# Block choices added to the attention scores by four 32-row products per group

**Profile.** The page is one execution under the profiler, slowest core; times in us unless marked ns, Lnnn a source line. Parts: engine busy times, 40 slices in busy tenths (PEclk is TensorE's granted clock), DMA queues, the critical chain, the costliest instruction groups (busy, mean ns, idle before and its releaser), DMA issues.

```text
span 2176.5 us, 42365 instructions; the slowest of 8 cores (2149.8 to 2176.5 us)
## 1 busy us (share of the span) xinstructions
PE 1991.2 (91%) x13132; PEld 948.2 (44%) x13132; DVE 1034.9 (48%) x1870; ACT 845.3 (39%) x1277; POOL 687.3 (32%) x657
## 2 busy tenths in 40 slices
PE   1787998999999999999988899989999999999997
PEld 1233444544444444444443345444444444444443
DVE  2466764443255434343556876543425533443343
ACT  2565454556553111111334554546565411111110
POOL 1566300100024444344444640010102343334334
PEclk9999999999999999999999999999999999999999
DMA  9684631010144444553561026010102431212112
GB/s 173 179 114 68 90 68 49 2 40 2 40 84 87 76 63 76 49 88 59 117 110 51 20 42 115 2 50 2 40 2 61 105 58 20 52 27 46 33 68 88
DMA packets 40434, 136.94 MB, mean 63 GB/s; under 512 B 8356, under 2 KB 8484, under 8 KB 33060
## 3 DMA queue, kind: packets, MB, share of 16 engines
q0 software_dynamic: 21936, 85.11, 25.3%
q1 hardware_dynamic: 18292, 49.13, 7.2%
HBM read 202.00 MB, written 17.32 MB: 101 GB/s over the span
## 4 chain that ended last, share of the span: by engine, by line
PE 79%; DMA 7%; DVE 5%; issue 4%; POOL 2%; ACT 2%; DVEq 0%; SPq 0%; another core or an unknown queue 0%; POOLq 0%; ACTq 0%
PE PS L1014 20%; PE PS L1006 19%; PE PS L979 10%; PE PS L987 5%; PE PS L996 4%; PE PS L871 4%; PE PS L945 4%; PE PS L923 3%; PE PS L891 2%; PE PS L919 2%; DMA SB<-w_ada 2%; DMA SB<-w_kvq 2%; PE PS L858 1%; DVE SB L1228 1%; DVE SB L1218 1%
## 5 line engine op out<-in xcount | busy, mean ns | idle before, releaser
L1427 POOL TENSOR_TENSOR SB<-SB 128x512 f32<-128x512 f32 x320 | 407.0, 1273 | 1112.1 <-DVE SB L1347 1020.5
L1006 PE MATMUL PS<-SB 128*128 128x512 bf16 x2048 | 488.3, 383 | 7.6 <-DVE SB L1211 7.3
L1014 PE MATMUL PS<-SB 128*128 128x512 bf16 x2048 | 481.9, 379 | 2.0 <-DVE SB L1353 1.8
L1112 ACT ACTIVATE SB<-PS 128x512 f32<-128x512 f32 x256 | 152.6, 597 | 684.7 <-PE PS L1006 684.7
L1101 ACT ACTIVATE SB<-PS 128x1024 bf16<-128x1024 f32 (+3 forms) x382 | 329.4, 914 | 171.7 <-PE PS L923 107.1
L1353 DVE SCALAR_TENSOR_TENSOR SB<-PS,SB 128x512 bf16<-128x512 f32 x256 | 176.9, 691 | 419.6 <-ACT SB L1112 419.6
L1014 PEld LDWEIGHTS PS<-SB 128*128 128x128 bf16 x2048 | 200.1, 98 | 245.0 <-issue 5.9
L1347 DVE TENSOR_TENSOR SB<-PS,SB 128x512 f32<-128x512 f32 x320 | 220.5, 690 | 177.6 <-PE PS L1014 107.4
L1006 PEld LDWEIGHTS PS<-SB 128*128 128x128 bf16 x2048 | 197.7, 98 | 241.0 <-issue 15.0
L979 PE MATMUL PS<-SB 128*128 128x512 bf16 x1024 | 242.1, 379 | 8.7 <-DVE SB L1337 6.1
L871 PE MATMUL PS<-SB 128*128 128x512 bf16 x808 | 217.6, 394 | 8.9 <-ACT SB L1071 7.2
(11 more groups left out here) (106 smaller groups left out, 1636.7 us busy)
## 6 DMA issues: line engine op xcount, KB each, us to landing
SB<-x SPq DMA_DIRECT2D x32, 512.0 KB, 7.2
SB<-w_up POOLq DMA_DIRECT2D x16, 1024.0 KB, 9.3
SB<-w_down POOLq DMA_DIRECT2D x16, 1024.0 KB, 9.5
SB<-w_ada POOLq DMA_DIRECT2D x24, 512.0 KB, 15.8
SB<-w_ada POOLq DMA_DIRECT2D x48, 256.0 KB, 4.4
SB<-w_kvq POOLq DMA_DIRECT2D x8, 1024.0 KB, 16.3
SB<-w_gate POOLq DMA_DIRECT2D x8, 1024.0 KB, 10.5
xsp<-SB SPq DMA_DIRECT2D x16, 512.0 KB, 3.4
```

Source lines behind the costliest of these rows:

```text
L1006: ins = e.matmul(ps(it.t.b, 512), w[:, k, fc:fc + 128], h[:, k], start=k == 0, stop=k == 7)
L1014: ins = e.matmul(ps(it.t.b, 512), u[:, f, it.tq * 128:(it.tq + 1) * 128], w[:, f], start=f == 0, stop=f == 7)
L1427: e.tensor_tensor(out=xh, in0=xh, in1=yt(it.n), op=ALU.add).then_inc(sem['xadd'], 1)
```

**Old kernel.**

| | before |
|---|---|
| median of 3 runs | 2175.33 us |
| profiled execution | 2178.14 us |
| span of its slowest core | 2176.5 us |
| TensorE busy | 1991.2 us (91%) |
| VectorE busy | 1034.9 us (48%) |
| ScalarE busy | 845.3 us (39%) |
| GpSimd busy | 687.3 us (32%) |
| TensorE share of the chain that ended last | 79% |

**Reference program.**

```python
gate = jnp.einsum('bhsd,bhnd->bhsn', qh, k_mean)          # queries x 8 block means
gate = jnp.where(past[None, None], gate, NEG_INF)
_, sel = lax.top_k(gate, 3)
...
s_sel = jnp.einsum('bhqd,bhqtld->bhqtl', qc, kg) * scale   # keys of the chosen blocks
s_own = jnp.einsum('bhqd,bhld->bhql', qc, k_own) * scale   # own block, causal
p = jax.nn.softmax(jnp.concatenate([s_sel, s_own], axis=-1), axis=-1)
out = einsum(p_sel, vg) + einsum(p_own, v_own)
```

**Change tried.** The block rows are laid out so that 32 rows hold 4 heads with 8 blocks each, four times over: each of the two products per head and both steps of a group read their own 32 partitions. There are now two such tiles per quarter (heads 0 to 3 and heads 4 to 7). TensorE issues the four block products of a group (two steps, two heads) first, after waiting for the banks of both steps, and then the four score products. The preparation on VectorE writes four copies instead of two, and TensorE turns eight tiles instead of four, four times in the kernel.

```diff
-        biasq = bf(TR + 4320, 4, 2, 8, 8)
-        biasT = [bf(TR + 5344 + i * 1024, 512) for i in range(2)]
+        biasq = bf(CMP + 2048, 8, 4, 4, 8)
+        biasT = [[bf(o, 512) for o in (TR + 4320, TR + 5344)], [bf(o, 512) for o in (TR + 6368, S0 + 23552)]]
...
                 elif it.k == 'att_qk':
                     A = QA(it.s)
                     e.wait_ge(sem['qkd'], 52 * (it.l + 1))
+                    if it.kind == 'mb' and it.steps[0]['bias']:
+
+                        if it.steps[0]['c'] == 0 and it.steps[0]['p'] == 0:
+                            e.wait_ge(sem['bt'], it.l * 2 + it.s - 1)
+                        for i, s_ in enumerate(it.steps):
+                            need(e, s_['t'])
+                        for i, s_ in enumerate(it.steps):
+                            p, q0 = s_['p'], s_['q0']
+                            bt = biasT[it.s % 2][p // 2]
+                            for hf in range(2):
+                                r0 = 64 * i + 32 * hf
+                                r = r0 + (2 * p + hf) % 4 * 8 + s_['c'] // 2
+                                one = identb[r0:r0 + 32, r:r + 1].to_broadcast([32, 128])
+                                e.matmul(ps(s_['t'].b + hf, 512)[:, q0:512], one, bt[r0:r0 + 32, q0:512], start=True, stop=False)
                     for s_ in it.steps:
-                        need(e, s_['t'])
+                        if it.kind == 'sw' or not s_['bias']:
+                            need(e, s_['t'])
...
-                            if s_['bias']:
-                                bt = biasT[it.s % 2]
-                                if s_['c'] == 0 and p == 0:
-                                    e.wait_ge(sem['bt'], it.l * 2 + it.s - 1)
-                                for hf in range(2):
-                                    r = hf * 64 + (2 * p + hf) * 8 + s_['c'] // 2
-                                    one = identb[hf * 64:(hf + 1) * 64, r:r + 1].to_broadcast([64, 128])
-                                    e.matmul(ps(b + hf, 512)[:, q0:512], one, bt[hf * 64:(hf + 1) * 64, q0:512], start=True,
-                                             stop=False)
                             for hf in range(2):
                                 r = slice(hf * 64, (hf + 1) * 64)
                                 ins = e.matmul(ps(b + hf, 512)[:, q0:512], kT[r, p, ks], A[r, 4 + p, q0:512],
...
                 elif it.k == 'gb2':
-                    o = psh(it.t.b, 4, 128)
-                    for t in range(4):
-                        ins = e.transpose(o[:, t], biasq[:, t].rearrange('p a b c -> p (a b c)'), identb)
+                    o = psh(it.t.b, 2, 4, 128)
+                    for h in range(2):
+                        for t in range(4):
+
+                            ins = e.transpose(o[:, h, t], biasq[:, 2 * t + h].rearrange('p a b c -> p (a b c)'), identb)
...
-                    for dd in range(2):
-                        b_ = biasq[:, 2 * t:2 * t + 2, dd]
-                        e.tensor_scalar(out=b_[:, :, :, 0:nb], in0=rk.rearrange('p (a b) c -> p a b c', a=2), scalar1=NEG,
+                    for dd in range(4):
+                        b_ = biasq[:, 4 * t:4 * t + 4, dd]
+                        e.tensor_scalar(out=b_[:, :, :, 0:nb], in0=rk.rearrange('p (a b) c -> p a b c', a=4), scalar1=NEG,
                                         scalar2=None, op0=ALU.mult)
                         ins = e.memset(b_[:, :, :, nb:nb + 1], 0.0)
...
-                    e.tensor_copy(out=biasT[it.s % 2], in_=psh(it.t.b, 512)).then_inc(sem['bt'], 1)
+                    for h in range(2):
+                        ins = e.tensor_copy(out=biasT[it.s % 2][h], in_=psh(it.t.b, 2, 512)[:, h])
+                    ins.then_inc(sem['bt'], 1)
```

**Estimate beforehand.** The prediction took TensorE to be the bound where the change acts. It summed -21 us (slots) + 9 (row changes) + 4 (new waits) = -8 us, giving 2167 us, with a range of 2152 to 2183 us.

**Effect.** New time over old: 1.0043, so close to no change.

The kernel takes 2185.49 us (median; 2175.33 us before). The ratio is 1.0043, with a 95% interval from 1.0027 to 1.0059: slower by some 9 us, and outside the range of the prediction. (Some executions are disturbed, as the one of 2490.59 us among the five of the kernel after, in which four cores show a granted clock of 0.81 for 0.98 on the others; they are left out of every ratio here, but not of the medians in us.)

What follows compares the result with a forecast made beforehand.

Steps and rivals of the forecast that it cites:

- TensorE as the bound of the attention's second half: Last two quarters of each layer's attention: TensorE's products follow almost without gaps; ScalarE waits more for scores than they for it.
- Four 32-row products run together and save a slot of 0.22 us: Block products, 96 groups of four: each group loses one 0.22 us slot, 21 us off TensorE, all on the path.
- one more change of row grouping: Per group, from 32-row block products to 64-row scores: 0.09 us (0.31 rather than 0.22), 96 times, 9 us back.
- Four us for the new waits: First block product of a group waits for both steps' banks, the second's formerly asked 0.44 us later: 4 us estimated.
- The longer preparation as free: VectorE's longer preparation, four times in the kernel, was claimed to be off the path; no cost counted.
- The named way to a slower time: 32-row block products one after another: two slots more, 42 us, with the 9 us about 2226 us; over 2% slower: 0.04.

**Why the prediction was wrong.**

The main cause: the changed kernel asks for the PSUM banks of both steps before the first product of a group. A block product is one that adds the block rows to the scores. That wait, put into the kernel before by itself, lengthened the stretches from the first to the last block product (387.0 us in the two layers together) by 11.9 us and the whole kernel by 0.36% (0.15 to 0.58%), about 8 us. In the changed kernel TensorE idled 19.0 us before the block products until an exponential had ended, and 4.1 us before.

Why it costs so much is a closed loop. The first scores of a group come, the exponential starts 0.87 us after the group's first product (0.76 us before the change), the two exponentials take 1.94 us, and the next group's first product follows 0.25 us after the second of them. 0.87 + 1.94 + 0.25 = 3.06 us, and no group was shorter on any core: one with little filler work, which had taken 2.65 us, took 3.07 us, and the shortest, without filler, went from 2.04 to 3.06 us. The same sum gives the shortest group of each kernel that has the wait. With the wait alone it is 0.76 + 1.94 + 0.25 = 2.95 us (measured 2.95). In the changed kernel with block products of 64 rows it is 0.97 + 1.94 + 0.25 = 3.16 us (measured 3.16). In the changed kernel with exponentials over half of the queries it is 0.88 + 1.08 + 0.25 = 2.21 us (measured 2.21). Before, a group started on the first step's banks while the second exponential was still running. Groups with much filler work give little back: most win only their 0.10 us. A group right behind one of the shortest wins more (from 3.78 to 3.19 us), as TensorE had waited there for exponentials before the change as well, 0.70 us.

Step by step:

- TensorE as the bound of the attention's second half: right before the change, and the reason why a shorter group looked like a gain. After it, TensorE and ScalarE take turns in the short groups.
- Four 32-row products run together and save a slot of 0.22 us, 21 us in all, less 9 us for one more change of row grouping: right in their sum. From the first block product to the filler a group took 0.87 us instead of 0.97 us (from 512.46 to 513.43 us in the trace before), and with block products of 64 rows in the otherwise unchanged new kernel the stretches were 11.1 us longer, for 12 us in the sum. The gap from the first of the four to the scores was 0.33 us, 0.11 us over a slot of 0.22 us, for the 0.09 us assumed for the change from 32 to 64 rows. That this 0.11 us is the price of the change, and not of four products starting together, no run tested by itself. By the Trainium skill, page "TensorEngine Tiling (Array Packing)", section "Tiling Modes", a change of the tiling mode drains TensorE; the 0.11 us fit that, without showing a drain as such.
- Four us for the new waits: this step failed. The prediction saw that the exponentials' 1.94 us were close to the shortest distance of groups, and gave the wait a fifth of the gain. It cost 11.9 us by itself, and another 5.3 us came with putting both steps' block products first, which delays the first scores: 17.2 us in place of 4. Read directly, TensorE's waits for exponentials before the block products rose by 14.9 us, from 4.1 to 19.0 us. The loop should have been added up, from the trace of the kernel before: 0.76 us to the first exponential, 0.09 us more by the prediction's own price for the change of rows, and 1.94 us for two exponentials are 2.79 us, without the step to the next product. The 1.94 us alone lie below the shortest group; the whole loop doesn't. In that trace 24 of the 96 groups took less than 3 us (2.04 to 2.99 us). An estimate from these distances, the medians of the cores: bringing each, less its 0.10 us, up to 3.06 us costs 18.9 us in all, and 19.0 us of waits were measured.
- The longer preparation as free: probably wrong, by a little. The stretch ahead of the block products, from the first gate product on, was 2.4 us longer at its shortest and 4.7 us in the medians' means, for kernels with the new preparation against those with the old. Run alone, the preparation gave a ratio of 1.0005 (0.9990 to 1.0021), so the times of the whole kernel don't show it; and the kernel with the wait alone, which has the old preparation, has 179.3 us in that stretch, for 175.7 us before and 182.5 us after.
- The named way to a slower time, 32-row products one after another: it didn't happen.

The sum with measured terms: -11.1 for the slots net of the change of rows, +11.9 for the wait, +5.3 for the order, +2.4 to 4.7 for the preparation: +8.5 to +10.8 us. Measured were 0.43% (0.27 to 0.59%) of 2175.33 us, 9.4 us. The first three terms are differences from one kernel to the next and add up to the 6.1 us of the block stretch by construction; the last one is the uncertain term.

That the exponentials decide was shown by taking them away as a limit: with half of each left out in both kernels, the changed one's stretches with block products were 5.7 us shorter than the other's (375.2 for 380.9 us), where with whole ones they are 6.1 us longer (393.1 for 387.0 us). The Trainium skill, page "TensorEngine Tiling (Array Packing)", says in its section "Performance Considerations", under "PSUM Bottleneck", that a faster TensorE by tiling may leave the emptying of PSUM as the bottleneck. Here the 19.0 us of waits for exponentials and their fall to 2.7 us with half of each left out agree that the emptying held TensorE up. But the faster products were not what made it so: 14.2 us of such waits came with the wait for four banks alone, at the old speed of the products.

**What to carry to other kernels.**

Before products are gathered from several steps in order to run them together, add up the loop that the gathering closes: from the group's first product to its first result, all readers of the group's banks, and the start of the next group. If that sum is above the pace of the shortest groups, the gathering takes away the overlap that the buffers gave, however much the products themselves gain. The average distance of groups (over 4 us here) hides this, as the long groups give back only a little of what the short ones lose. Count the groups that are shorter than the sum, and add up what each lacks: here 24 of 96 lacked 18.9 us, against the 11.1 us that the 32-row products gave.

**What the runs showed of the hardware that was not expected.**

Four products of 32 rows and 512 columns ran together, with a busy time of 0.40 us for the four, as a pair of 64 rows has 0.39 us. But the next products, of 64 rows, came 0.33 us after their start, where they come 0.22 us after a pair of 64 rows. In place of two pairs of 64 rows (0.43 us in the changed kernel with block products of 64 rows) the four saved 0.10 us and not a whole slot of 0.22 us.

The next group's first product started 0.25 us after the end of the exponential that it waited for, in the changed kernel (522.01 to 522.26 us), with 64-row block products (533.97 to 534.22 us) and with the wait alone (513.33 to 513.58 us).

A busy time of TensorE that falls, by 13 us here, didn't mean a shorter stretch: the block stretch grew by 6.1 us meanwhile.
